# Expert gathers handled in groups of four sets in place of eight

**Profile.** One profiled execution on the slowest core, in us unless ns is written; L12 is line 12 of the kernel. 1 busy time (PEld: TensorE's weight loads), 2 busy tenths in 40 slices (PEclk: granted clock), 3 DMA queues, 4 the chain that ended last, 5 costly groups with the idle time before them and its releaser, 6 DMA issues.

```text
span 1501.6 us, 17592 instructions
## 1 busy us (share of the span) xinstructions
PE 1227.3 (82%) x6525; PEld 887.3 (59%) x6525; DVE 1043.9 (70%) x1923; ACT 425.6 (28%) x738; POOL 563.7 (38%) x626
## 2 busy tenths in 40 slices
PE   6998898577886556566766578999999999899997
PEld 4545575244442222222222237989989999899996
DVE  5777467988588775876666646677777768575555
ACT  1145313121102110211111114333345556243342
POOL 4100025777777777777777732001010000000000
PEclk9996899799898887877777799999999999999999
DMA  9934049999999999999999986778757555356651
GB/s 328 359 120 169 1 152 371 378 409 400 408 409 409 409 409 400 409 410 409 409 410 410 409 332 230 265 254 288 274 195 264 169 183 183 113 168 222 203 190 70
DMA packets 179708, 435.45 MB, mean 290 GB/s; under 512 B 13881, under 2 KB 84610, under 8 KB 179638
## 3 DMA queue, kind: packets, MB, share of 16 engines
q0 software_dynamic: 84384, 306.26, 51.8%
q1 hardware_dynamic: 94214, 126.18, 25.1%
q10 hardware_dynamic: 1040, 2.10, 0.4%
HBM read 433.44 MB, written 2.14 MB: 290 GB/s over the span
## 4 chain that ended last, share of the span: by engine, by line
PE 46%; POOL 29%; issue 10%; DVE 8%; DMA 4%; ACT 2%; SPq 0%; DVEq 0%; POOLq 0%
POOL arena L773 22%; PE quad L1457 14%; POOL ring L773 7%; PE quad_a L1562 7%; PE quad_a L1471 6%; PE quad_a L1167 3%; PE quad_a L1263 2%; PE quad L1245 2%; DMA ring<-in_ffn_w_gu_dram 2%; PE quad_a L1639 2%; PE quad_a L1411 2%; PE quad_a L1627 2%; DMA arena<-in_peer_v_dram,arena 1%; PE quad_a L1485 1%; DVE ring L2052 1%
## 5 line engine op out<-in xcount | busy, mean ns | idle before, releaser
L1411 PE MATMUL quad_a<-arena 128*128 128x512 f32 x384 | 205.1, 699 | 120.0 <-DMA arena<-in_peer_v_dram,arena 120.0
L1411 PEld LDWEIGHTS quad_a<-arena 128*128 128x128 f32 x384 | 85.3, 227 | 239.1 <-issue 238.8
L773 POOL DMA_INDIRECT arena<-in_peer_v_dram,arena x193 | 191.3, 991 | 60.7 <-issue 58.3
L1457 PE MATMUL quad<-u_hi,w_hi 128*128 128x256 f32 x704 | 198.9, 282 | 3.4 <-DVE u_lo L1954 3.3
L1457 PE MATMUL quad<-u_lo,w_hi 128*128 128x256 f32 x704 | 198.7, 282 | 0.0
L1457 PE MATMUL quad<-u_hi,w_lo 128*128 128x256 f32 x704 | 198.6, 282 | 0.0
L1912 DVE TENSOR_TENSOR w_lo<-ring,w_hi 128x2048 fp32r<-128x2048 f32 x66 | 150.7, 2289 | 52.4 <-ACT w_hi L957 52.1
L773 POOL DMA_INDIRECT arena<-in_peer_u_dram,arena x168 | 162.9, 970 | 58.1 <-issue 50.6
L716 POOL DMA_DIRECT2D arena<-in_w_ada_dram x60 | 31.9, 533 | 400.3 <-DVE arena L1705 398.2
L951 ACT ACTIVATE arena<-ident,arena 128x128 f32<-128x128 f32 x192 | 59.6, 389 | 339.2 <-DVE arena L2059 339.2
L2069 DVE SCALAR_TENSOR_TENSOR hx<-arena,hx 128x1024 f32<-128x1024 f32 x46 | 59.0, 1284 | 135.8 <-DMA arena<-in_peer_v_dram,arena 135.5
(11 more groups left out here) (365 smaller groups left out, 2406.6 us busy)
## 6 DMA issues: line engine op xcount, KB each, us to landing
ring<-in_ffn_w_gu_dram SPq DMA_DIRECT2D x44, 1024.0 KB, 8.7
arena<-in_w_ada_dram POOLq DMA_DIRECT2D x60, 512.0 KB, 6.1
ring<-in_ffn_w_down_dram SPq DMA_DIRECT2D x22, 1024.0 KB, 4.9
ring<-in_w_mix_in_dram SPq DMA_DIRECT2D x20, 1024.0 KB, 6.7
arena<-in_peer_w_query_dram SPq DMA_DIRECT2D x4, 2048.0 KB, 7.9
ring<-in_w_ada_dram POOLq DMA_DIRECT2D x12, 512.0 KB, 10.7
arena<-in_w_in_dram SPq DMA_DIRECT2D x3, 2048.0 KB, 34.0
arena<-in_w_out_dram SPq DMA_DIRECT2D x2, 2048.0 KB, 11.2
```

The lines of the kernel that those rows point to most:

```text
L773: gp.indirect_dma_start(out=rows_of(n), out_offset=None, in_=t["peer_" + kind][0], in_offset=bass.IndirectOffsetOnAxis(ap=expert[tt][:, sl ...
L1411: last = te.matmul(sum_side[tt][:, cols], diag[:, i % DIAGS], rows_of(n)[:, cols], start=(slot == pe_slots[0]), stop=(slot == pe_slots[-1] ...
L1457: last = te.matmul(psum[c][:, w * SEQ:(w + 1) * SEQ], weight[a][:, k, (c % 2) * P:(c % 2 + 1) * P], (u_hi, u_lo)[b][:, k], start=(k == 0 a ...
```

**Starting point.**

| | before |
|---|---|
| median of three runs | 1502.32 us |
| the profiled execution's own time | 1503.46 us |
| its span | 1501.6 us |
| TensorE busy | 1227.3 us (82%) |
| VectorE busy | 1043.9 us (70%) |
| ScalarE busy | 425.6 us (28%) |
| GpSimd busy | 563.7 us (38%) |
| packets of the queue of the gathers | 306.26 MB, 51.8% of 16 engines' span |
| all DMA | 435.45 MB, mean 290 GB/s |

**Reference program.**

```python
def chunk(xc):
    q = (xc @ w_query).reshape(PEER_CHUNK, PEER_HEADS, 2, PEER_SUBKEY_DIM)
    s = jnp.einsum('chpd,hpnd->chpn', q, sub_keys).astype(jnp.float32)
    s1, i1 = lax.top_k(s[:, :, 0], PEER_TOPK)
    s2, i2 = lax.top_k(s[:, :, 1], PEER_TOPK)
    ...
    best, flat = lax.top_k(cand, PEER_TOPK)
    ...
    g = jax.nn.softmax(best, axis=-1)
    u_sel = jnp.take(u, experts, axis=0)
    act = jax.nn.gelu(jnp.einsum('cd,chkd->chk', xc, u_sel).astype(jnp.float32), approximate=False)
    v_sel = jnp.take(v, experts, axis=0)
    return jnp.einsum('chk,chkd->cd', (g * act).astype(v.dtype), v_sel)
```

**Modification.** GB, the number of sets in a group, goes from 8 to 4, so that there are 32 groups a tile in place of 16. Gelu, gate product and diagonals go by the smaller group, and the order of the gathers alternates by four. The group numbers at which other work is slipped in are rewritten for the smaller groups, to about the same place in the list of sets.

```diff
-        GB = 8
+        GB = 4
...
-        ROUTE_AT = {1: 1, 5: 2, 11: 3, 18: 4}
-        KEYS_AT = {3: (0, 2), 4: (0, 3), 9: (1, 0), 10: (1, 1), 14: (1, 2), 16: (1, 3)}
-        NORM1_AT, QUERY1_AT = 1, 2
+        ROUTE_AT = {3: 1, 11: 2, 23: 3, 37: 4}
+        KEYS_AT = {7: (0, 2), 9: (0, 3), 19: (1, 0), 21: (1, 1), 29: (1, 2), 33: (1, 3)}
+        NORM1_AT, QUERY1_AT = 3, 5
+        TURN_AT, SCALE_AT, UP_AT, EARLY_AT = GROUPS + 5, GROUPS + 7, GROUPS + 13, 49
...
-                turn, odd = divmod(group - QUERY1_AT, 2)
-                if 1 <= turn <= 4:
-                    evac_query("ps" if odd else "pq", 1, QUARTERS1[turn - 1])
-                if (turn, odd) == (4, 1):
+                turn, step_of = divmod(group - QUERY1_AT, 4)
+                if 1 <= turn <= 4 and step_of % 2 == 0:
+                    evac_query("ps" if step_of else "pq", 1, QUARTERS1[turn - 1])
+                if (turn, step_of) == (4, 2):
...
-                turn, half = divmod(group - QUERY1_AT, 2)
-                if 1 <= turn <= 4 and half == 0:
+                turn, step_of = divmod(group - QUERY1_AT, 4)
+                if 1 <= turn <= 4 and step_of == 0:
                     key_scores(1, QUARTERS1[turn - 1])
-                if 0 <= turn < 4:
-                    query_half(QUARTERS1[turn], half)
+                if 0 <= turn < 4 and step_of % 2 == 0:
+                    query_half(QUARTERS1[turn], step_of // 2)
```

More of the change, by code:

```diff
@@ L994, in _ @@
                     soft(ROUTE_AT[group])
-                if group == GROUPS + 2:
+                if group == TURN_AT:
                     turn_root(0, 0)
-                if group == GROUPS + 6:
+                if group == UP_AT:
                     u_high(0, 0)
-                if 24 <= group < 24 + len(EARLY):
-                    round_slot(0)(*EARLY[group - 24])
+                if EARLY_AT <= group < EARLY_AT + len(EARLY):
+                    round_slot(0)(*EARLY[group - EARLY_AT])
                 diag_group(group)
-                turn, odd = divmod(group - QUERY1_AT, 2)
-                if 1 <= turn <= 4:
-                    evac_query("ps" if odd else "pq", 1, QUARTERS1[turn - 1])
-                if (turn, odd) == (4, 1):
+                turn, step_of = divmod(group - QUERY1_AT, 4)
+                if 1 <= turn <= 4 and step_of % 2 == 0:
+                    evac_query("ps" if step_of else "pq", 1, QUARTERS1[turn - 1])
+                if (turn, step_of) == (4, 2):
                     sc_e.wait_ge(a_free.sem, len(a_jobs))
@@ L2112, in _ @@
                         add_sum(tb)
-                if group == GROUPS + 2:
+                if group == TURN_AT:
                     turn_sum(0, 0)
-                if group == GROUPS + 3:
+                if group == SCALE_AT:
                     turn_scale(0, 0)
-                if group == GROUPS + 6:
+                if group == UP_AT:
                     u_parts(0, 0)
-                if 25 <= group < 25 + len(EARLY):
-                    lo_slot(0)(*EARLY[group - 25])
+                if EARLY_AT < group <= EARLY_AT + len(EARLY):
+                    lo_slot(0)(*EARLY[group - EARLY_AT - 1])
             def split_mix(*slots):
```

**Effect.** New time over old: 1.0066, so slower.

The kernel with groups of four took 1515.47 us in the median of 10 runs (1509.72 to 1519.13), the kernel before 1504.5 us on the same occasions (1502.2 to 1508.86). The ratio is 1.0066, with a 95% interval of 1.0047 to 1.0084: slower, by 7 to 13 us.

What follows compares the result with a forecast made beforehand. Transfers were taken to limit the gathers (410 GB/s, DMA share 1.03), so only the two ends could move. About 2 + 2 - 1 = 3 us less gave 1499.2 us, range 1495 to 1503.5.

Steps and rivals of the forecast that it cites:

- the front of the gathers: Front of the gathers, 260 to 280 us: cheaper v rows come earlier and give 1 to 3 us back.
- The price of closer routing bursts: Routing steps during the gathers: pair search and pick stand 8 sets apart instead of 16, costing 1 us.
- The tail: End of the gathers: TensorE's last burst shrinks to six rows, about half its 4 us lag goes, 2 us saved.
- The added small instructions: Gather stretch: 32 more gelus and 32 more gate products lie in slack, so no cost.
- The rival: Gathers: held buffers run the queue dry, about 3 us at three or four routing bursts; about 1508 us; slower, chance 0.08.
- Behind the gathers: Layers after the last add: nearly all of the roughly 3 us saving is passed on to them.

**Why the prediction was wrong.**

The forecast was 1499.2 us, 3 us faster, and the kernel became 0.66% slower (interval 0.47 to 0.84%).

**The step that failed** is the one on the front of the gathers: that v rows, which cost VectorE less, would come earlier and give "1 to 3 us back". It counted VectorE's work per set (one set is one gathered row for each of 128 tokens) and not its order. VectorE's program puts the first gate product behind the first group's dots and two more. That product needs the first gelu, and ScalarE does the first gelu only after four query evacuations, the last of which TensorE delivers at about 244 us whatever the group size. With groups of eight VectorE had ten dots to do until then and waited 5.03 us; with groups of four it had six, and waited 9.59 us while the seventh row lay in its buffer. GpSimd needed that buffer, stopped for 7.3 us, and from 245 to 250 us the rate was 39 GB/s where it had been 415 before: (415 - 39)/410 x 5 = 4.6 us of transfers lost. **This is the main cause of the measured outcome,** about half of the 0.66%. With the first 16 of the first tile's 128 slots (a slot is one of a token's experts) put back to groups of eight and everything else by four, the ratio fell from 1.0066 to 1.0031, and the time from the ninth gather to the last add from 678.4 us to the 672.1 us of the kernel before. With only the first 16 slots by four, in a kernel otherwise unchanged, it rose to 678.1 us and the ratio to 1.0038. With the first gelu moved ahead of three of the four evacuations, and all groups still of four, the wait fell to 0.60 us and the ratio to 1.0033. The forecast had this wait before its eyes in a small form: it took a stop of GpSimd of 2.3 us in the kernel before for a part of the stretch from 260 to 280 us, but that stop ended at 248.32 us, behind the first gate product, and it is the one that grew to 7.3 us.

A page's rule stands behind this: the Trainium skill, "TensorE: Matmul & The Clock Gate", section "Architectural detail: the array is 16× 32×32, not 1× 128×128", says that ScalarE and VectorE take their instructions in strict order. The trace agrees: the seventh row had landed at 231.81 us, and its dot started at 246.77 us, straight after the product, with no wait of its own.

**The price of closer routing bursts** was put at 1 us. The windows behind one burst, that of 360 to 370 us, show a loss of transfers of 2.6 us after and 0.8 us before. With fours kept only in slots 16 to 127 of the first tile the same dip lost 3.1 us, the time from the ninth gather to the last add was 3.1 us longer than before, and the kernel took 1.0023 times the time before (1.0012 to 1.0034); there the price fits, and is higher than was said. With only the first 16 slots by eight the dip lost 3.0 us as well, but the last add was not late, and in that trace it was the part behind the last add that was longer (603.3 us for 599.4 and 600.2). What makes up the last 0.2 to 0.3% stays open.

**The tail** was given 2 us, by halving TensorE's lag of 4 us behind the last row. The burst did halve, from 22.90 to 12.23 us, but the lag went only from 3.95 to 3.45 us: 0.5 us, so this term was put too high. A part of that may be the clock: the granted clock was 0.50, the lower of TensorE's two levels (1.2 GHz), from 898 to 900 us after the change, in a burst that began at 896 us behind an idle stretch; before, in a burst that ran from 879 us, it was 1.00 (2.4 GHz) from 884 us on. With only the first 16 slots put back to groups of eight, and the tail still by four, the granted clock was 1.00 from 890 us on, through the last sums, and the lag was 2.17 us, close to the 2 us that were forecast. But with the last 16 slots put back to groups of eight the ratio was 1.0064 (1.0043 to 1.0084), so whatever the tail is worth is too little to show in the times.

**The added small instructions**, gelus and gate products, were put down to slack. VectorE's busy time went from 1043.9 to 1045.5 us and ScalarE's from 425.6 to 435.5 us; no run took them by themselves.

**The rival** that the forecast named, at 1508 us, had the mechanism, late gates that hold buffers until the queue runs dry, but put it down to three or four bursts of routing at about 3 us each. The first and largest hole is a single one, before any burst, and comes from ScalarE's order; that the rival's time was nearer is in part luck.

**Behind the gathers** the profiled execution lost another 8.0 us. The forecast put this at nothing: it passed its saving on to the layers behind as if they kept their length. Traces of kernels with eights in the whole second tile scatter by 4.5 us there (599.4 to 603.9 us), so a single trace says little about it. In this one, sixteen matmuls right behind the last add took 3.78 us for 2.05; a transfer of weights for the feed-forward layer, on the chain that ended last, took 14.24 us for 12.43; and twelve matmuls behind it took 5.49 us for 3.04. Both groups of matmuls ran at a granted clock of 0.50, before at 1.00. All four kernels with fours in the second tile took 603.2 us or more from the last add to the end, and three of four traces with eights there 600.2 us or less. That the groups of four are the reason isn't shown.

**What to carry to other kernels.**

Where engines take instructions in order, a smaller group doesn't only shorten the pipeline; it moves each hand-over earlier in the consumer's program. Look at the first hand-over of a pipeline: if its producer is tied up by other work until a fixed date, the consumer will only reach the wait sooner, and everything behind it in its queue (here the freeing of buffers) waits too. In a stretch that transfers limit, ask first at which date each engine gives a buffer back, and only then how much work it has.

**What the runs showed of the hardware.**

The last gathers of the kernel before ended unevenly. From 893 to 896 us windows show a DMA share of 0.06 to 0.07, about one sixteenth, while the last row is awaited (then 0.15 and 0.04 until 898 us):

```profile
891.00:892.00 1.00, 1.00 (x4) 0.45 (x3) 0.00 (x0) 0.98 (x3) 0.00 (x0) 1.00 0.50 201
...
894.00:895.00 1.00, 1.00 (x4) 0.45 (x3) 0.55 (x1) 0.00 (x0) 0.00 (x0) 1.00 0.06 25
895.00:896.00 1.00, 1.00 (x3) 0.38 (x2) 0.00 (x0) 0.00 (x0) 0.00 (x0) 1.00 0.06 25
```

By these shares about one engine of 16 still works while the others are done, and the last add of a row starts only at 898.28 us. The Trainium skill, "DMA: Bandwidth & Descriptors", section "Why a DMA increments its semaphore by 16 and not by 1", says that a transfer's engines finish independently and only the full count means that all has landed; the trace agrees. With groups of four the queue was less full (8.1 us from issue to landing in the median of v rows, 16.8 before), and the mean rate stood at 406 GB/s until 902 us, with the last row used at 905.00. So the mean rate can overstate what reaches the end. With only the first 16 slots put back to groups of eight, GpSimd's issue, counted from the ninth gather, was 3.3 us behind that of before at set 128 and 10.8 us at the last one, and yet the last add was not late at all; that the fuller queue of before lost this time again to its slowest engine is an explanation, not shown by a run.
